# Prompt triangular inverse of the gated delta rule: one 128-block per chunk, or two 64-blocks and a correction

## The chip, the cores and the metric

One Trainium2 chip, all 8 of its cores. Each core takes one of the 8 prompt sequences (2048 tokens) and 16 of the 128 decode sequences (8 tokens each, 128 rows together) and runs the same program on them. The metric is the device time in microseconds of the slowest core.

## The reference, cut to what matters

The model is one layer with an RG-LRU branch and a gated delta rule branch. The part that is touched is the chunked delta rule, which inverts a unit triangular matrix per chunk and head by repeated squaring:

```python
kb = kc * bc[..., None]
M = jnp.where(strict, jnp.einsum('nbhik,nbhjk->nbhij', kb, kc) * decay, 0.0)
P = -M
Tinv = jnp.broadcast_to(jnp.eye(C, dtype=M.dtype), M.shape)
for _ in range((C - 1).bit_length()):
    Tinv = Tinv + jnp.einsum('nbhij,nbhjk->nbhik', Tinv, P)
    P = jnp.einsum('nbhij,nbhjk->nbhik', P, P)
u = jnp.einsum('nbhij,nbhjv->nbhiv', Tinv, vc * bc[..., None])
w = jnp.einsum('nbhij,nbhjk->nbhik', Tinv, kb * jnp.exp(gc)[..., None])
...
v_new = u_i - w_i @ S;  o_i = q_i @ S + a_i @ v_new;  S = S * exp(gl_i) + k_i.T @ v_new
```

The reference works in chunks of 64. The result doesn't depend on the chunk length, and the kernel uses chunks of 128.

## The kernel before, in words

The program has phases with a full barrier between them: input norm and scalars, the delta rule branch (`_phase_gdn`), the RG-LRU branch, the merge and the output projection. Only the delta rule phase is touched; it runs from about 130 to 1345 us.

It takes the 8 heads in 4 pairs. For a pair, three streams of work are recorded in turn: head A and head B on the prompt (`gdn_stream`, 4 segments of 512 tokens, so 4 chunks of 128 per segment), and the decode rows of both heads (`gdn_samples`). This text calls one segment of one pair a stage: 4 pairs by 4 segments are 16 stages, counted from 0. In a stage each head does, in this order: projections of v, q, k with convolution, activation and normalisation; the gate projection (tag `1proj`); transposes of k and v into `ktv`, then `kg` and `kdec` from its k half, the decay masks `gA` and `gB`, the products k k and k q in `pk2`, and from them P in `py[0]` and `aqk` (`2chunk`, to line 939); the doubling (`3dbl`); u and w (`4ubw`); the serial chain over the 4 chunks with the state (`6chain`); the output path (`7opath`).

The doubling keeps P in `py[.][:, :, 0]`, its transpose in `pt`, and the running inverse Y in `py[.][:, :, 1]`. It starts from P, transposed by PE and copied to `pt[0]` by ACT (lines 931 to 936), and Y = P + I, one POOL operation (line 937). Each iteration makes Z = P Y, which DVE adds to Y, and X = P P and B, its transpose, which ACT copies out. The iteration count is `nit` (line 943), 7 for the prompt: one first squaring, then k = 2 to 7, where the last has Z alone.

The order on each engine is made by a list scheduler (`_schedule_epoch`, line 107). It always takes the operation that can start first by its own estimates, in steps of 0.1 us, and among those the one with the longest path behind it; an operation that depends on the one just before it on its own engine counts as ready 0.12 us later, so that another is put between. Waits follow from buffers: every reader and writer of a buffer is recorded, a write waits for all earlier readers, and a read of a PSUM bank counts as a write of it. Matmuls up to the next signalled one form one unit.

Each stream has its own PSUM banks: (0, 1, 2) for head A, (4, 5, 6) for head B, (3, 7) for the decode rows. `ps()` hands a stream its banks in rotation, so the user of a bank waits for the readers of the user three calls earlier; `ps2()`, used for `pk2`, always takes the first two. In the order of calls after `pk2` come `pp` (the transposes of P), then `pX`, `pB`, then for each k `pZ`, `pX`, `pB`; so `pZ` of k = 2 has the bank that `pp` had. The matmuls of iteration k all name P, its transpose and Y of the iteration before as reads.

## Time and profile before

| | us |
|---|---|
| median of 2 runs (1981.52 to 1982.13) | 1981.82 |
| the profiled execution, its own time | 1980.24 |
| its span on the slowest core, from first to last instruction | 1978.6 |
| span of the fastest core | 1964.1 |

The profile is of the slowest core. Busy time per engine is a mean over phases with different limits, so the parts below go by stretches of the delta rule phase. PE is TensorE, PEld its weight loads, DVE VectorE, ACT ScalarE, POOL GpSimd. PEclk is the clock granted to TensorE as a share of 2.4 GHz: 1.00 is 2.4, 0.50 is 1.2, and values between are stretches that had both.

### The profile page before, as it was taken

The numbers are of one execution on the slowest core, as the hardware profiler recorded it, in microseconds if no ns is written. First come the engines' busy times: TensorE is split into PE (matmuls) and PEld (weight loads), VectorE is DVE, ScalarE is ACT, GpSimd is POOL, SyncE is SP. The second block draws the span as 40 slices with busy tenths as digits, with TensorE's granted clock in tenths as the row PEclk, the third lists the DMA queues.
The fourth block names the chain that finished last, engine by engine and source line by source line (L and its number), as shares of the span: only waits on it lengthen the run. The fifth ranks groups of instructions, "written<-read, shape, count | busy, mean of one in ns | idle before, by whom it ended". The sixth has DMA issues, their size and how long they took to land.

```text
span 1978.6 us, 32536 instructions; the slowest of 8 cores (1964.1 to 1978.6 us)
## 1 busy us (share of the span) xinstructions
PE 1298.0 (66%) x8415; PEld 740.2 (37%) x8494; DVE 1284.0 (65%) x2615; ACT 1033.4 (52%) x2193; POOL 699.1 (35%) x789
## 2 busy tenths in 40 slices
PE   1447657576665676575576575665655547999986
PEld 0424435344344344253344343442222213444432
DVE  1646885785875967857766866856999892212254
ACT  2236555565565566565566565465776761111135
POOL 1024405324124144143145034135676662222225
PEclk9768777777787787777878777878778878999988
DMA  4330010400100301001200100002001003122067
GB/s 105 96 65 1 17 28 1 71 19 1 43 1 1 78 11 29 15 1 43 33 12 9 38 1 1 17 8 44 13 15 17 11 0 65 22 44 43 1 187 247
DMA packets 42802, 72.14 MB, mean 36 GB/s; under 512 B 3479, under 2 KB 21015, under 8 KB 42395
## 3 DMA queue, kind: packets, MB, share of 16 engines
q1 hardware_dynamic: 30526, 46.42, 7.8%
q0 software_dynamic: 12096, 23.63, 7.4%
q8 instruction: 75, 1.23, 0.3%
q14 instruction: 105, 0.86, 0.2%
HBM read 74.94 MB, written 18.73 MB: 47 GB/s over the span
## 4 chain that ended last, share of the span: by engine, by line
PE 38%; issue 22%; DVE 21%; ACT 10%; POOL 5%; DMA 3%; DVEq 1%; POOLq 0%; ACTq 0%; SPq 0%
PE ps L379 36%; DVE s_gcv L410 6%; PE ps L383 2%; DVE s_lxc L410 2%; DVE s_gpy L396 2%; ACT L391 2%; DVE s_s L410 1%; DVE s_lh L740 1%; POOL s_ggB L396 1%; ACT s_gth L391 1%; ACT s_gcv L391 1%; POOL s_lbb L396 1%; DMA s_xt<-xp 1%; POOL s_ggA L396 1%; DVE s_gvn L410 1%
## 5 line engine op out<-in xcount | busy, mean ns | idle before, releaser
L379 PE MATMUL ps<-s_xn,s_gw 128*128 128x512 bf16 (+1 forms) x1246 | 311.1, 408 | 60.2 <-DVE s_s L410 17.3
L410 DVE SCALAR_TENSOR_TENSOR s_gcv<-ps,s_vecs,s_gcv 128x509 f32<-128x509 f32 (+3 forms) x360 | 225.9, 656 | 56.9 <-ACT s_gcv L391 48.0
L396 POOL TENSOR_TENSOR s_gsq<-s_gcv 128x512 bf16<-128x512 f32 (+1 forms) x80 | 81.7, 1035 | 482.7 <-DVE s_gcv L410 443.1
L379 PEld LDWEIGHTS ps<-s_xn,s_gw 128*128 128x128 bf16 x1280 | 129.9, 112 | 218.0 <-issue 144.5
L379 PE MATMUL ps<-s_gpy,s_gpt 128*128 128x128 bf16 x1568 | 165.3, 238 | 52.1 <-DVE s_gpy L396 21.1
L396 DVE TENSOR_TENSOR s_gpy<-ps,s_gpy 128x512 bf16<-128x512 f32 (+1 forms) x208 | 135.7, 659 | 93.0 <-PE ps L379 88.5
L410 DVE SCALAR_TENSOR_TENSOR s_mt<-s_ms,ps 128x512 f32<-128x512 f32 (+1 forms) x80 | 48.6, 608 | 194.5 <-PE ps L379 193.1
L391 ACT ACT_TABLE_LOAD x101 | 129.6, 1283 | 41.3 <-PE ps L379 20.2
L379 PE MATMUL ps<-s_gsq,s_onesb 128*128 128x512 bf16 (+1 forms) x79 | 37.0, 490 | 161.5 <-DVE s_gdn_out L410 134.5
L379 PEld LDWEIGHTS ps<-s_gpy,s_gpt 128*128 128x128 bf16 x1568 | 114.1, 107 | 76.8 <-issue 75.1
L391 ACT ACTIVATE s_ms<-ps 128x512 f32<-128x512 f32 (+1 forms) x80 | 42.5, 533 | 189.2 <-PE ps L379 189.2
L391 ACT ACTIVATE s_gcv<-ps,s_vecs 128x512 f32<-128x512 f32 (+1 forms) x120 | 72.5, 622 | 127.3 <-PE ps L379 72.5
L379 PE MATMUL ps<-s_xn,s_mw 128*128 128x512 bf16 (+1 forms) x628 | 122.2, 349 | 19.6 <-DMA s_mw<-winr 19.0
L415 ACT CAST s_gpy<-ps 128x512 bf16<-128x512 f32 (+1 forms) x208 | 120.0, 577 | 20.8 <-PE ps L379 18.6
L391 ACT ACTIVATE s_gth<-s_gcv 128x512 f32<-128x512 f32 (+1 forms) x120 | 64.5, 562 | 125.2 <-DVE s_gcv L410 122.2
L415 ACT CAST s_gpt<-ps 128x512 bf16<-128x512 f32 (+1 forms) x208 | 121.7, 586 | 1.2 <-PE ps L379 0.9
L379 PE MATMUL ps<-s_xn,s_lwg 128*128 128x512 bf16 (+1 forms) x312 | 79.6, 407 | 52.8 <-DVE s_lsg L410 52.4
L410 DVE SCALAR_TENSOR_TENSOR s_lxc<-s_lzp,s_vecs,s_lxc 128x512 f32<-128x512 f32 (+1 forms) x120 | 101.2, 860 | 3.3
L396 POOL TENSOR_TENSOR s_merged<-s_mt 128x512 bf16<-128x512 f32 (+1 forms) x40 | 44.3, 1107 | 152.0 <-DVE s_mt L410 150.8
L379 PE MATMUL ps<-s_gpt,s_gpy 128*128 128x128 bf16 x784 | 91.8, 246 | 3.2 <-DVE s_gpy L396 3.0
L410 DVE SCALAR_TENSOR_TENSOR s_s<-s_s,s_eglb,ps 128x128 bf16<-128x128 f32 (+1 forms) x256 | 83.8, 342 | 14.5 <-PE ps L379 9.3
L379 PEld LDWEIGHTS ps<-s_xn,s_mw 128*128 128x128 bf16 x640 | 57.7, 98 | 80.3 <-issue 20.7
(207 smaller groups left out, 3115.3 us busy)
## 6 DMA issues: line engine op xcount, KB each, us to landing
s_xt<-xp SPq DMA_DIRECT2D x16, 512.0 KB, 7.0
s_gw<-winr POOLq DMA_DIRECT2D x32, 256.0 KB, 4.9
o_sgs<-s_snew SPq DMA_DIRECT2D x32, 256.0 KB, 2.3
s_xn<-xp SPq DMA_DIRECT2D x16, 512.0 KB, 6.5
yp<-s_xn SPq DMA_DIRECT2D x16, 512.0 KB, 4.0
s_mw<-winr POOLq DMA_DIRECT2D x16, 256.0 KB, 4.5
s_lwx<-winr POOLq DMA_DIRECT2D x8, 256.0 KB, 3.6
s_lwg<-winr POOLq DMA_DIRECT2D x8, 256.0 KB, 3.8
```

Of the source, the lines that this page charges most:

```text
L379: self.S.op("pe", lambda e, o=out, l=lhsT, r=rhs, a=start, b=stop: e.matmul(o, lhsT=l, rhs=r, start=a, stop=b), reads=reads, writes=writes ...
L383: self.S.op("pe", lambda e, o=out, i=in_, d=ident: e.transpose(out=o, in_=i, identity=d), reads=reads, writes=writes, signal=signal, dur=0.12)
L391: return e.activation(out=o, in_=i, func=f, bias=b, scale=s, **kw)
L396: self.S.op(eng, lambda e, o=out, a=in0, b=in1, p=op: e.tensor_tensor(out=o, in0=a, in1=b, op=p), reads=reads, writes=writes, dur=self.edu ...
L410: e.scalar_tensor_tensor(out=o, in0=a, scalar=s, in1=b, op0=p, op1=q), reads=reads, writes=writes,
L415: self.S.op("act", lambda e, o=out, i=in_: e.copy(out=o, in_=i), reads=reads, writes=writes, dur=0.25 + _fsz(out) / 1200.0)
L740: e.tensor_tensor_scan(out=o, data0=a, data1=b, initial=i0, op0=ALU.mult, op1=ALU.add),
```

## The change

For the prompt streams (the decode rows keep their code), the strictly triangular 128 by 128 P of a chunk is cut with two constant masks: `bd64`, ones in the two 64 by 64 blocks on the diagonal, and `offur`, ones in the block off it. `w["on"]` gets the off-diagonal block, `py[0]` is masked in place. Both are transposed by PE into the same bank `pp` and copied out by two ACT copies, the off-diagonal one into the k half of `ktv`. The doubling runs with `nit` = 6. With Yd the inverse of the block-diagonal part, the full inverse is Yd plus Yd times the off-diagonal block times Yd, and `4ubw` applies the second term to the results: one product Z of the block with Yd (copied to `on`), u from Yd (copied to `sq`), w from Yd in the other orientation (copied to `vf`), and then two more groups of matmuls that add Z times these to u and to w in PSUM. The rest of the stage is the same.

```diff
+        self.bd64 = sb("bd64", [128, 128], BF16)
+        self.offur = sb("offur", [128, 128], BF16)
...
+            if not sample:
+                self.tt("pool", w["on"][:, cs, :], w["py"][0][:, cs, 0, :], mask3(self.offur), ALU.mult, [bP(0, 0), cb], [wb_["on"]])
+                self.tt("pool", w["py"][0][:, cs, 0, :], w["py"][0][:, cs, 0, :], mask3(self.bd64), ALU.mult, [bP(0, 0), cb], [bP(0, 0)])
+                for c in range(nch):
+                    self.tr(ppv[:, 512 + c * 128:512 + (c + 1) * 128], w["on"][:, c, :], self.idb[:], [wb_["on"], cb], [ppb], signal=False)
             for c in range(nch):
                 self.tr(ppv[:, c * 128:(c + 1) * 128], w["py"][0][:, c, 0, :], self.idb[:], [bP(0, 0), cb], [ppb],
                         signal=(c == nch - 1))
             self.cp("act", w["pt"][0][:, cs, :], ppv[:, 0:nch * 128].rearrange("p (c t) -> p c t", t=128), [ppb], [bT(0, 0)])
+            if not sample:
+                self.cp("act", w["ktv"][:, 0, cs, :], ppv[:, 512:512 + nch * 128].rearrange("p (c t) -> p c t", t=128), [ppb], [wb_["ktv"]])
             self.tt("pool", w["py"][1][:, cs, 1, :], w["py"][0][:, cs, 0, :], mask3(self.idb), ALU.add,
                     [bP(0, 0), cb], [bY(1, 0)])
...
-            nit = 3 if sample else 7
+            nit = 3 if sample else 6
...
+                pz_, pzb_ = self.ps()
+                for c in range(nch):
+                    self.mm(pz_[:, c * 128:(c + 1) * 128], w["ktv"][:, 0, c, :], Yd(c), True, True, [wb_["ktv"], bY(yb, 0)], [pzb_],
+                            signal=(c == nch - 1))
+                self.cp("act", w["on"][:, cs, :], v3(pz_), [pzb_], [wb_["on"]])
+                pu, pub = self.ps()
+                for c in range(nch):
+                    self.mm(pu[:, c * 128:(c + 1) * 128], Yd(c), w["ktv"][:, 1, c, :], c == 0, False, [bY(yb, 0), wb_["ktv"]], [pub],
+                            signal=(c == nch - 1), sgc=True)
+                self.cp("act", sq3, v3(pu), [pub], [wb_["sq"]])
+                pw0, pw0b = self.ps()
+                for c in range(nch):
+                    self.mm(pw0[:, c * 128:(c + 1) * 128], Yd(c), w["kg"][:, c, :], True, True, [bY(yb, 0), wb_["kg"]], [pw0b],
+                            signal=(c == nch - 1))
+                self.cp("act", vf3, v3(pw0), [pw0b], [wb_["vf"]])
+                for c in range(nch):
+                    self.mm(pu[:, c * 128:(c + 1) * 128], w["on"][:, c, :], sq3[:, c, :], False, True, [wb_["on"], wb_["sq"]], [pub],
+                            signal=(c == nch - 1), sgc=True)
+                pw2, pw2b = self.ps()
+                for c in range(nch):
+                    self.mm(pw2[:, c * 128:(c + 1) * 128], w["kg"][:, c, :], Yd(c), c == 0, False, [bY(yb, 0), wb_["kg"]], [pw2b],
+                            signal=False, sgc=True)
+                for c in range(nch):
+                    self.mm(pw2[:, c * 128:(c + 1) * 128], vf3[:, c, :], w["on"][:, c, :], False, True, [wb_["vf"], wb_["on"]], [pw2b],
+                            signal=(c == nch - 1), sgc=True)
```

## Rows read from the trace of the kernel before

**Rows 1.** The page, busy time: us, share of span, instructions.

```profile
PE 1298.0 (66%) x8415; PEld 740.2 (37%) x8494; DVE 1284.0 (65%) x2615; ACT 1033.4 (52%) x2193; POOL 699.1 (35%) x789
```

**Rows 2.** Windows: length; busy PE, PEld, DVE, ACT, POOL; PEclk; DMA share, GB/s.

```profile
150.00:1340.00 1190.00, 763.31 (x5744) 486.56 (x5775) 859.62 (x2026) 698.61 (x1557) 390.37 (x405) 0.77 0.09 20
```

**Rows 3.** Timeline of DVE, P of head A in first and last stage: start, us.

```profile
158.06 0.69 DVE L396 TENSOR_TENSOR s_gpy<-ps,s_ggB 128x512 bf16<-128x512 f32 x1
...
1304.98 0.69 DVE L396 TENSOR_TENSOR s_gpy<-ps,s_ggB 128x512 bf16<-128x512 f32 x1 [5.83 <-POOL s_ggB L396]
```

**Rows 4.** Timeline of POOL in stage 12.

```profile
1070.29 1.27 POOL L396 TENSOR_TENSOR s_ggA<-s_ggB,s_uincl 128x512 f32<-128x512 f32 x1 [1.93 <-PE ps L383]
...
1077.39 1.05 POOL L396 TENSOR_TENSOR s_ggB<-s_ggB,s_nbeta 128x512 f32<-128x512 f32 x1
1078.39 1.16 POOL L396 TENSOR_TENSOR s_gpy<-s_gpy,s_idb 128x512 bf16<-128x512 bf16 x1
1079.51 1.05 POOL L396 TENSOR_TENSOR s_gkg<-s_gktv,s_egc 128x512 bf16<-128x512 bf16 x1
1080.51 1.15 POOL L396 TENSOR_TENSOR s_gpy<-s_gpy,s_idb 128x512 bf16<-128x512 bf16 x1
1081.62 2.06 POOL L396 TENSOR_TENSOR s_gkd<-s_gktv,s_kdc 128x512 bf16<-128x512 bf16 x2
1083.63 2.06 POOL L396 TENSOR_TENSOR s_ggA<-s_uincl,s_gtok 128x512 f32<-128x512 f32 x2
```

**Rows 5.** Timeline of DVE in stage 12: P, then the adds of Z.

```profile
1075.38 0.69 DVE L396 TENSOR_TENSOR s_gpy<-ps,s_ggB 128x512 bf16<-128x512 f32 x1 [3.95 <-POOL s_ggB L396]
...
1078.61 0.69 DVE L396 TENSOR_TENSOR s_gpy<-ps,s_ggB 128x512 bf16<-128x512 f32 x1 [1.75 <-POOL s_ggB L396]
...
1083.32 1.36 DVE L396 TENSOR_TENSOR s_gpy<-ps,s_gpy 128x512 bf16<-128x512 f32 x2
1085.31 1.36 DVE L396 TENSOR_TENSOR s_gpy<-ps,s_gpy 128x512 bf16<-128x512 f32 x2 [0.63 <-PE ps L379]
...
1092.82 0.69 DVE L396 TENSOR_TENSOR s_gpy<-ps,s_gpy 128x512 bf16<-128x512 f32 x1 [0.17 <-PE ps L379]
...
1093.94 0.68 DVE L396 TENSOR_TENSOR s_gpy<-ps,s_gpy 128x512 bf16<-128x512 f32 x1
```

**Rows 6.** Timeline of DVE, second add of the doubling, first and last stage.

```profile
168.16 0.69 DVE L396 TENSOR_TENSOR s_gpy<-ps,s_gpy 128x512 bf16<-128x512 f32 x1 [0.29 <-PE ps L379]
...
1311.08 1.36 DVE L396 TENSOR_TENSOR s_gpy<-ps,s_gpy 128x512 bf16<-128x512 f32 x2 [3.22 <-POOL s_gkd L396]
```

**Rows 7.** Timeline of ACT in stage 12: copies of the doubling, then w.

```profile
1086.84 0.59 ACT L415 CAST s_gpy<-ps 128x512 bf16<-128x512 f32 x1
1087.32 0.59 ACT L415 CAST s_gpt<-ps 128x512 bf16<-128x512 f32 x1
...
1095.25 0.59 ACT L415 CAST s_gwT<-ps 128x512 bf16<-128x512 f32 x1
```

**Rows 8.** Timeline of PE in stage 12: groups of four matmuls.

```profile
1079.45 0.58 PE L383 MATMUL ps<-s_idb,s_gpy 128*128 128x128 bf16 x4 [2.85 <-DVE s_gpy L396]
1079.83 0.63 PE L379 MATMUL ps<-s_gpy,s_gpt 128*128 128x128 bf16 x4
1080.26 0.63 PE L379 MATMUL ps<-s_gpt,s_gpy 128*128 128x128 bf16 x4
...
1094.78 0.38 PE L379 MATMUL ps<-s_gpy,s_gkg 128*128 128x128 bf16 x4 [0.51 <-DVE s_gpy L396]
1094.99 0.39 PE L379 MATMUL ps<-s_gktv,s_gpy 128*128 128x128 bf16 x4
```

**Rows 9.** Windows of stage 12, columns as in the second group: start of doubling, doubling.

```profile
1077.00:1084.00 7.00, 4.30 (x49) 4.01 (x49) 3.73 (x10) 4.37 (x10) 7.00 (x8) 0.76 0.01 2
1084.00:1094.00 10.00, 7.44 (x119) 6.75 (x120) 7.35 (x14) 9.92 (x21) 1.69 (x2) 1.00 0.09 28
```

**Rows 10.** Tile gcT, decode convolution on DVE: ns min/median/max, first and last start.

```profile
L410 DVE SCALAR_TENSOR_TENSOR s_gcv<-s_gcT,s_vecs,s_gcv x72: 236/270/1166, 143.1 to 1153.7; 128x48 f32<-128x48 f32 x24, 128x32 f32<-128x32 f32 x24, 128x16 f32<-128x16 f32 x24
```

More of the change, by code:

```diff
@@ L371, in ps2, with mm @@
         return self.pst[i // 2], [self.psb[i], self.psb[i + 1]]
-    def mm(self, out, lhsT, rhs, start, stop, reads, writes, signal=None):
+    def mm(self, out, lhsT, rhs, start, stop, reads, writes, signal=None, sgc=False):
         if signal is None:
@@ L378, in mm @@
             d *= 4
-        self.S.op("pe", lambda e, o=out, l=lhsT, r=rhs, a=start, b=stop: e.matmul(o, lhsT=l, rhs=r, start=a, stop=b),
-                  reads=reads, writes=writes, signal=signal, dur=d)
+        if sgc:
+            fn = lambda e, o=out, l=lhsT, r=rhs, a=start, b=stop: e.matmul(o, lhsT=l, rhs=r, start=a, stop=b, skip_group_check=True)
+        else:
+            fn = lambda e, o=out, l=lhsT, r=rhs, a=start, b=stop: e.matmul(o, lhsT=l, rhs=r, start=a, stop=b)
+        self.S.op("pe", fn, reads=reads, writes=writes, signal=signal, dur=d)
     def tr(self, out, in_, ident, reads, writes, signal=True):
@@ L514, in _consts @@
             self.asel(t[:], t[:], pat, op, 0, cm, [cb], [cb])
+        self.bd64 = sb("bd64", [128, 128], BF16)
+        self.offur = sb("offur", [128, 128], BF16)
+        self.memset("pool", self.bd64[:], 0.0, [cb])
+        self.memset("pool", self.bd64[0:64, 0:64], 1.0, [cb])
+        self.memset("pool", self.bd64[64:128, 64:128], 1.0, [cb])
+        self.memset("pool", self.offur[:], 0.0, [cb])
+        self.memset("pool", self.offur[0:64, 64:128], 1.0, [cb])
         self.selT = sb("selT", [16, 128])
@@ L980, in gdn_stream @@
             S.tag = "4ubw"
-            pu, pub = self.ps()
-            pw2, pw2b = self.ps()
-            for c in range(nch):
-                self.mm(pu[:, c * 128:(c + 1) * 128], w["py"][yb][:, c, 1, :], w["ktv"][:, 1, c, :], True, True,
-                        [bY(yb, 0), wb_["ktv"]], [pub], signal=(c == nch - 1))
-            for c in range(nch):
-                self.mm(pw2[:, c * 128:(c + 1) * 128], w["kg"][:, c, :], w["py"][yb][:, c, 1, :], True, True,
-                        [bY(yb, 0), wb_["kg"]], [pw2b], signal=(c == nch - 1))
+            if sample:
+                pu, pub = self.ps()
+                pw2, pw2b = self.ps()
+                for c in range(nch):
+                    self.mm(pu[:, c * 128:(c + 1) * 128], w["py"][yb][:, c, 1, :], w["ktv"][:, 1, c, :], True, True,
+                            [bY(yb, 0), wb_["ktv"]], [pub], signal=(c == nch - 1))
+                for c in range(nch):
+                    self.mm(pw2[:, c * 128:(c + 1) * 128], w["kg"][:, c, :], w["py"][yb][:, c, 1, :], True, True,
+                            [bY(yb, 0), wb_["kg"]], [pw2b], signal=(c == nch - 1))
+            else:
+                Yd = lambda c: w["py"][yb][:, c, 1, :]
+                sq3 = w["sq"][:, 0:n].rearrange("p (c t) -> p c t", t=128)
+                vf3 = w["vf"][:, 0:n].rearrange("p (c t) -> p c t", t=128)
+                pz_, pzb_ = self.ps()
[3 more added lines that the diff above has]
+                self.cp("act", w["on"][:, cs, :], v3(pz_), [pzb_], [wb_["on"]])
+                pu, pub = self.ps()
+                for c in range(nch):
[10 more added lines that the diff above has]
+                            signal=(c == nch - 1), sgc=True)
+                pw2, pw2b = self.ps()
+                for c in range(nch):
+                    self.mm(pw2[:, c * 128:(c + 1) * 128], w["kg"][:, c, :], Yd(c), c == 0, False, [bY(yb, 0), wb_["kg"]], [pw2b],
+                            signal=False, sgc=True)
+                for c in range(nch):
+                    self.mm(pw2[:, c * 128:(c + 1) * 128], vf3[:, c, :], w["on"][:, c, :], False, True, [wb_["vf"], wb_["on"]], [pw2b],
+                            signal=(c == nch - 1), sgc=True)
```

## Prediction

> **What bounds the kernel now.** I read the page's busy times first: no engine is above 66% of the span [rows 1]. In the windows view of the delta rule phase it is no different: in 1190 us DVE is busy 72%, PE 64%, ACT 59%, POOL 33% [rows 2]. So no engine is full over the phase, and what a change is worth there is a question of which work follows which. The timeline of DVE shows the rhythm: P of head A is made 16 times, at 158.06 in stage 0 and at 1304.98 in stage 15 [rows 3], so a stage lasts (1304.98 - 158.06) / 15 = 76.5 us. Heads A and B run side by side through the same steps, and within a head the three banks in rotation leave almost no room for one step to pass another. I therefore count how far the change moves the end of u and w in a stage, and multiply by 16.
>
> I take stage 12 as the pattern, where the decode rows disturb little. POOL is the first thing to look at: from 1070.29 it works without a gap through masks, `kg`, Y = P + I and `kdec` to 1083.68, and then does `gA` for the next segment [rows 4]. DVE waits for it at both heads' P, 3.95 us at A and 1.75 us at B [rows 5]. Then comes the doubling: the adds of the two heads come in couples 1.99 us apart, the last two at 1092.82 and 1093.94 [rows 5]. In one such interval ACT makes four copies, 0.48 from one start to the next [rows 7], and in the window of the doubling it is busy 9.92 of 10.00 us [rows 9]: ACT sets the pace there. At the end the last add is done at 1094.62, PE starts the two groups of w and u at 1094.78 [rows 8], and the copy of w starts at 1095.25 [rows 7], 0.63 us after the add.
>
> **The change, part by part.** Per stage it takes away, for two heads, one iteration: 24 matmuls, 4 ACT copies, 2 DVE adds. It adds 4 POOL masks, 8 transposes, 8 ACT copies (the transposed block, `on`, `sq`, `vf` for each head) and 32 matmuls. Over a stage that is 4 ACT copies and 8 matmuls (besides the transposes) more, not less. None of these sums decides by itself, since the engines have room; the places do.
>
> (a) *The iteration.* Where both heads run in step it is one interval, -1.99 us [rows 5].
>
> (b) *The masks on POOL.* No row shows these two operations, but Y = P + I has their form, two bf16 inputs of 512 elements, one of them a 128-wide constant read four times: 1.16 and 1.15 us, and 1.12 from its start to the next [rows 4]. Four of them are 4 x 1.12 = 4.5 us more of POOL in a stretch that has no gap. Their direct effect is small for B: P of B must pass two masks, 2.3 us, but Y = P + I no longer stands ahead, 1.1 us saved, and eight transposes instead of four cost some 0.4 us more (a group of four takes 0.38 at 2.4 GHz, 0.63 at 1.2 [rows 8]): together +1.6 us. That is the lower end.
>
> The upper end comes from a new wait. The copy of the transposed block writes the k half of `ktv`, so it must wait until POOL has read it for `kg` and `kdec`. The same copy holds the bank `pp`, and that bank is the one that Z of k = 2 gets. So Z of k = 2 now waits for `kg` and `kdec` as well as for Y = P + I; before, neither was needed until u and w (1094.78 [rows 8]) or the chain behind them. Behind Z is everything: its add writes Y, and the matmuls of k = 3 name Y as a read; only X and B of k = 2 can go ahead. In effect the doubling of both heads starts when the whole POOL block is through. Before, in stage 12 the block ended at 1083.68, 8.3 us after P of A [rows 4, 5]. Then it ends at 8.3 + 4.5 = 12.8, and after some 0.55 us for the last wait and a group of matmuls (0.63 at most [rows 8]) the second head's first add starts at 13.4. Before, the second head's first add came 10.1 us after P of A in stage 0, and in stage 15 at 1311.08 + 0.68 - 1304.98 = 6.8 [rows 3, 6]; the mean of all 16 stages is 9.5. So +3.9 us; in stage 12 itself (8.6) it would be +4.8. I take +3.9, since kg and kdec sit behind the masks by the scheduler's own rule: their path is shorter.
>
> (c) *What the wait gives back.* X and B of k = 2 and their four copies are done during the wait. So the first interval isn't four ACT copies but two DVE adds, 1.36 us [rows 5] instead of 1.99: -0.6 us. The same lull hides the two extra copies of the transposed block; were it not there, they would cost 2 x 0.48 = 1.0 us in a stretch where ACT is full [rows 7].
>
> (d) *u and w.* Before, 0.63 us from the add to the start of the copy of w. Now, for a head alone: Z group and `on` at +0.42 (the start of the copy is 0.26 us behind the start of its own group [rows 7, 8]), `sq` and `vf` follow at 0.48 each, `vf` ends at 0.42 + 0.96 + 0.59 = 1.97, the last group follows and the copy of w starts at 2.35: +1.7 us. But the heads end 1.1 us apart [rows 5] and have eight ACT copies between them; for the second, its three start behind the first's at about +0.8 instead of +0.42, and w of the first comes between: copy of w at some 3.1, +2.5 us. For both, DVE's u waits no longer than w. I take +2.2; were PE at 1.2 GHz, four groups on the path add 4 x 0.25 = 1.0, so up to +3.2.
>
> (e) *Hidden or nothing.* The 8 transposes and the 8 extra matmuls are covered by the wait of (b) and by the copies of (d); groups of four start 0.21 us apart at 2.4 GHz and 0.43 at 1.2 [rows 8], so without that cover they cost 0.8 to 1.7 us a stage. The reuse of `on`, `sq`, `vf` adds no wait: each is next written in the following segment, behind the chain. By the count of calls `pp` shared a bank with `pk2` in two stages of three, and its transposes waited for `aqk` there; with one iteration less the count is a multiple of three and this is gone, but the masks now stand in the same place. The masks' constants are made once.
>
> Sum per stage: -1.99 + 3.9 - 0.6 + 2.2 = +3.5; times 16 = +56 us. Against the profiled execution's own 1980.2 this is 2036; the median of the runs shown is 1.6 higher. I predict **2036 us**. For the range: the low end has +1.6 in (b), nothing in (c), +2.0 in (d): +1.6 a stage, 26 us, 2006. The high end has stage 12's +4.8, no (c), +3.2 in (d): +6.0, 96 us, 2076.
>
> **Two rules weighed.** In the window where the doubling starts, PE idles 2.85 us for P of B and the granted clock falls to 0.76; the groups behind it take 0.63 instead of 0.38 us, and in the next window it is 1.00 [rows 8, 9]. The Trainium skill ("TensorE: Matmul & The Clock Gate", Part 1) says the clock is half when PE has been idle and full after it has been busy; the trace agrees. The wait of (b) makes such an idle time longer, which is a rival below.
>
> Then DVE: the decode convolution's operations on two SBUF tensors take 270 ns in the median but up to 1166 [rows 10]. The Trainium skill ("GPSIMD Engine Reference", 1. Specifications) says that GpSimd shares its SBUF ports with VectorE, and that an operation with two SBUF inputs contends. By that rule more POOL time slows such operations; in the doubling DVE's adds have one input in PSUM and are 0.69 beside POOL or not [rows 5].
>
> **The rivals.** *The POOL hold does not show* (the scheduler fits `kg` and `kdec` in early, or the decode rows end last in any case): then -1.99, the masks' +1.6 and (d)'s +2.0 remain, +1.6 a stage: 2006. For it: in stage 12 `kg` of one head does run between two dependent masks. Against: POOL has no gap from 1070.29 on, so what goes early pushes something else late. *Faster*: one mechanism, POOL done before the second head's Z would come anyway, so that the whole interval is won, while the copies of (d) lie under the other head: -1.99 x 16 = -32, and what the two adds leave free on DVE, at most 2 x 0.69 x 16 = 22, on top: 1926 to 1948. It decides where the block plus 0.55 ends before the 9.5 us of now, so the four masks would have to cost POOL no more than 0.7 us together, not 4.5. *The clock*: PE leaves the longer wait at 1.2 GHz and stays there; 24 matmuls at the low rate are 6 groups x 0.43 = 2.6 us [rows 8] an interval instead of 1.99, for three or four intervals +2.2 a stage: +36 over the forecast, 2072. *Contention*: of the 18 decode operations of a pair [rows 10], if all fell beside POOL and on the path, 18 x 0.9 x 4 = 65 us more; I see room for three in 4.5 us, 11 us: 2047.
>
> **How the numbers follow.** My forecast 0.56, the hold that does not show 0.25, faster 0.04, the clock 0.10, contention 0.05. The range from 2004 to 2076 holds all but the faster case and some of the edges of the others, 8 in 10. A change of 2% is 39.6 us, about what a measurement of this kernel can tell from none; the border is 2021. Of the forecast about a fifth lies below it, and nearly all of the second case: same 0.32, slower 0.64, faster 0.04.
>
> **What would show it.** Right: POOL's block from the first `gA` to `kdec` some 4.5 us longer; the wait before the first add named for POOL or for the copy into `ktv`, and that add 13 us after P of A; five couples of adds a stage instead of six; three copies between the last add and w, which starts 2.4 to 3.1 us behind it; the stage at about 80 us. Wrong: the first add at 10 or 11 us, or a stage that gets its time back in the chain or the projections, because something there ended last that I did not see.

## The result and the profile after

The changed kernel takes 2086.9 us in the median of all runs, the kernel before 1981.7 beside it; the ratio, made as all ratios here without the runs in which one die fell to a lower clock, is 1.0524, 95% interval 1.0511 to 1.0536, or +104 us. The direction was forecast, the size was not: 2036 us, and a range that ended at 2076.

The profiled execution took 2086.9 us by its own time. Its page, busy time, and the window of the delta rule phase, which answer to [rows 1] and [rows 2]:

```profile
PE 1362.3 (65%) x8750; PEld 772.2 (37%) x8750; DVE 1255.6 (60%) x2583; ACT 1066.9 (51%) x2261; POOL 773.9 (37%) x858
```

```profile
150.00:1340.00 1190.00, 758.16 (x5603) 481.80 (x5601) 777.40 (x1849) 676.92 (x1497) 439.04 (x449) 0.75 0.09 20
```

POOL has 74.8 us more work, ACT 33.5, DVE 28.4 less, and still no engine is full. The granted clock in the window is 0.75, before 0.77. So the loss is again one of what follows what. The timeline of DVE, P of head A in the first and the last stage, answers to [rows 3]:

```profile
157.42 0.69 DVE L399 TENSOR_TENSOR s_gpy<-ps,s_ggB 128x512 bf16<-128x512 f32 x1
...
1400.45 0.69 DVE L399 TENSOR_TENSOR s_gpy<-ps,s_ggB 128x512 bf16<-128x512 f32 x1 [5.83 <-POOL s_ggB L399]
```

A stage lasts (1400.45 - 157.42) / 15 = 82.9 us instead of 76.5. That is +6.4, and 16 times that is 102 of the 104 us. Where in the stage they lie, I worked out from the timelines of both kernels as means over the stages 0 to 14, which another stage follows, in us after P of head A. The trace leaves buffer numbers out; which head an operation belongs to follows from the order in which the kernel issues its operations on each engine.

| | before | after | |
|---|---|---|---|
| last Y = P + I ends on POOL | 5.4 | 12.5 | +7.1 |
| second head's first add starts | 9.9 | 14.7 | +4.7 |
| last add ends | 21.1 | 23.7 | +2.6 |
| last copy of w ends | 22.4 | 27.7 | +5.3 |
| P of the next stage | 76.5 | 82.9 | +6.4 |

(Differences are of the unrounded means, here and below.) Stage 8 is close to the mean and shows each step; its P of head A is at 821.19. First the timeline of POOL, as in [rows 4]:

```profile
822.19 1.04 POOL L399 TENSOR_TENSOR s_gkg<-s_gktv,s_egc 128x512 bf16<-128x512 bf16 x1
823.20 1.04 POOL L399 TENSOR_TENSOR s_ggB<-s_ggB,s_nbeta 128x512 f32<-128x512 f32 x1
824.20 1.15 POOL L399 TENSOR_TENSOR s_gon<-s_gpy,s_offur 128x512 bf16<-128x512 bf16 x1
825.31 1.05 POOL L399 TENSOR_TENSOR s_gkd<-s_gktv,s_kdc 128x512 bf16<-128x512 bf16 x1
826.32 1.15 POOL L399 TENSOR_TENSOR s_gon<-s_gpy,s_offur 128x512 bf16<-128x512 bf16 x1
827.43 2.26 POOL L399 TENSOR_TENSOR s_gpy<-s_gpy,s_bd 128x512 bf16<-128x512 bf16 x2
829.64 1.10 POOL L399 TENSOR_TENSOR s_gkg<-s_gktv,s_egc 128x512 bf16<-128x512 bf16 x1
830.71 1.04 POOL L399 TENSOR_TENSOR s_gkd<-s_gktv,s_kdc 128x512 bf16<-128x512 bf16 x1
831.71 2.25 POOL L399 TENSOR_TENSOR s_gpy<-s_gpy,s_idb 128x512 bf16<-128x512 bf16 x2
```

The block ends 12.8 us after P of A, as forecast, but in another order: before, `kdec` came last and Y = P + I ahead of it [rows 4]; now both Y = P + I come last, behind the four masks and behind `kg` and `kdec` of both heads. Next PE, the products of k = 2 (X, B and Z for the first head, then for the second), and DVE, the adds behind them; they answer to [rows 8] and [rows 5]:

```profile
833.22 0.38 PE L382 MATMUL ps<-s_gpy,s_gpt 128*128 128x128 bf16 x4 [0.27 <-issue]
833.44 0.39 PE L382 MATMUL ps<-s_gpt,s_gpy 128*128 128x128 bf16 x4
833.66 0.39 PE L382 MATMUL ps<-s_gpy,s_gpt 128*128 128x128 bf16 x4
834.33 0.38 PE L382 MATMUL ps<-s_gpy,s_gpt 128*128 128x128 bf16 x4 [0.28 <-ACT s_gktv L418]
834.55 0.39 PE L382 MATMUL ps<-s_gpt,s_gpy 128*128 128x128 bf16 x4
834.77 0.39 PE L382 MATMUL ps<-s_gpy,s_gpt 128*128 128x128 bf16 x4
```

```profile
834.16 0.69 DVE L399 TENSOR_TENSOR s_gpy<-ps,s_gpy 128x512 bf16<-128x512 f32 x1 [4.32 <-PE ps L382]
...
835.47 0.68 DVE L399 TENSOR_TENSOR s_gpy<-ps,s_gpy 128x512 bf16<-128x512 f32 x1
...
842.19 1.38 DVE L399 TENSOR_TENSOR s_gpy<-ps,s_gpy 128x512 bf16<-128x512 f32 x2 [0.17 <-PE ps L382]
843.73 0.69 DVE L399 TENSOR_TENSOR s_gpy<-ps,s_gpy 128x512 bf16<-128x512 f32 x1 [0.16 <-PE ps L386]
```

Nothing of k = 2 ran ahead: the first head's products start at 833.22, 0.38 after its Y (the first of the two, ending about 832.84), the second head's at 834.33, 0.37 after its own (833.96). (Its row names the copy into `ktv`, which ended at 834.24, only because that was the last thing ACT had done; X needs only the casts before that.) And there are two groups in front of the one whose result the second add waits for, 834.33 and 834.55 ahead of 834.77. The copy of the second head's off block into `ktv` is here:

```profile
833.60 0.64 ACT L418 COPY s_gktv<-ps 128x512 bf16<-128x512 bf16 x1
```

It starts 1.85 us after `kdec` is done (831.75), so in this stage it doesn't wait for it; what the hold did is to put `kg` and `kdec` ahead of Y = P + I in POOL's row. Last, ACT between the last adds and w, which answers to the last of [rows 7]:

```profile
844.19 0.59 ACT L418 CAST s_gon<-ps 128x512 bf16<-128x512 f32 x1 [0.51 <-PE ps L382]
844.67 0.59 ACT L418 CAST s_gvf<-ps 128x512 bf16<-128x512 f32 x1
845.15 0.60 ACT L418 CAST s_gon<-ps 128x512 bf16<-128x512 f32 x1
845.63 0.62 ACT L418 CAST s_gvf<-ps 128x512 bf16<-128x512 f32 x1
846.11 1.12 ACT L418 CAST s_gsq<-ps 128x512 bf16<-128x512 f32 x2
847.06 0.65 ACT L418 CAST s_gwT<-ps 128x512 bf16<-128x512 f32 x1
...
847.80 0.66 ACT L418 CAST s_gwT<-ps 128x512 bf16<-128x512 f32 x1
```

The two heads' copies interleave. The first head's last add ends at 843.57 and its copy of w starts at 847.06, 3.5 us later; for the second it is 844.42 and 847.80, 3.4. Before, in stage 12, it was 1.1 for the first head and 0.63 for the second.

### The profile page after: what moved, and what is told of

Read it like the earlier page. It is cut to its first block, busy times and chain, and to the rows that moved or that the text cites. A ratio compares the mean times of both kernels' runs of the same rounds, so it can differ in the third digit from the quotient of the medians.

```text
span 2085.4 us, 33353 instructions; the slowest of 8 cores (2067.0 to 2085.4 us)
## 1 busy us (share of the span) xinstructions
PE 1362.3 (65%) x8750; PEld 772.2 (37%) x8750; DVE 1255.6 (60%) x2583; ACT 1066.9 (51%) x2261; POOL 773.9 (37%) x858
## 3 DMA queue, kind: packets, MB, share of 16 engines
q8 instruction: 77, 1.26, 0.2%
## 4 chain that ended last, share of the span: by engine, by line
PE 36%; issue 22%; DVE 18%; ACT 10%; POOL 8%; DMA 5%; DVEq 1%; POOLq 0%; ACTq 0%; SPq 0%
PE ps L382 33%; DVE s_gcv L413 6%; DVE s_lxc L413 2%; ACT L394 2%; PE ps L386 2%; DVE s_s L413 1%; POOL s_lbb L399 1%; POOL s_ggB L399 1%; PE ps L380 1%; ACT s_gcv L394 1%; DVE s_lh L750 1%; POOL s_gpy L399 1%; DMA yp<-s_xn 1%; ACT s_gth L394 1%; DMA s_wout<-wout 1%
## 5 line engine op out<-in xcount | busy, mean ns | idle before, releaser
L382 PE MATMUL ps<-s_xn,s_gw 128*128 128x512 bf16 (+1 forms) x1280 | 324.7, 417 | 67.1 <-DVE s_stg_gc L421 33.7
L399 DVE TENSOR_TENSOR s_gpy<-ps,s_gpy 128x512 bf16<-128x512 f32 (+1 forms) x176 | 113.8, 654 | 155.7 <-PE ps L382 152.2
L382 PE MATMUL ps<-s_gpy,s_gpt 128*128 128x128 bf16 x1312 | 145.9, 244 | 58.0 <-ACT s_gpt L418 19.6
L382 PEld LDWEIGHTS ps<-s_gpy,s_gpt 128*128 128x128 bf16 x1312 | 98.7, 109 | 84.9 <-issue 81.3
L418 ACT CAST s_gpy<-ps 128x512 bf16<-128x512 f32 (+1 forms) x176 | 101.9, 579 | 28.8 <-PE ps L382 27.1
L418 ACT CAST s_gpt<-ps 128x512 bf16<-128x512 f32 (+1 forms) x176 | 103.4, 588 | 0.6 <-PE ps L382 0.4
L399 DVE TENSOR_TENSOR s_gkq<-s_gcv,s_grt 128x512 bf16<-128x512 f32 (+1 forms) x80 | 54.1, 709 | 57.0 <-ACT s_grt L394 57.0
L413 DVE SCALAR_TENSOR_TENSOR s_s<-s_s,s_eglb,ps 128x128 f32<-128x128 f32 (+1 forms) x256 | 74.1, 342 | 22.9 <-PE ps L382 21.8
```

The source lines that it names most:

```text
L382: fn = lambda e, o=out, l=lhsT, r=rhs, a=start, b=stop: e.matmul(o, lhsT=l, rhs=r, start=a, stop=b)
L399: self.S.op(eng, lambda e, o=out, a=in0, b=in1, p=op: e.tensor_tensor(out=o, in0=a, in1=b, op=p), reads=reads, writes=writes, dur=self.edu ...
L413: e.scalar_tensor_tensor(out=o, in0=a, scalar=s, in1=b, op0=p, op1=q), reads=reads, writes=writes,
L418: self.S.op("act", lambda e, o=out, i=in_: e.copy(out=o, in_=i), reads=reads, writes=writes, dur=0.25 + _fsz(out) / 1200.0)
```

## The experiments

Times are medians of the same runs that make the ratios (for the changed kernel 2085.0 us). Not all kernels ran on the same chip, so each ratio is to the kernel before on its own chip, and a gain or loss in us is a difference of two ratios times 1981.7.

**What the parts cost.** Three kernels take one part away each.

`no_masks`: the two masking operations per head go, so that the doubling works on the unmasked block (and the result is another one).

```diff
-                self.tt("pool", w["on"]..., mask3(self.offur), ALU.mult, ...)
-                self.tt("pool", w["py"][0][:, cs, 0, :], ..., mask3(self.bd64), ALU.mult, ...)
```

> The changed kernel without the two masks on POOL (P goes into the doubling unmasked, and its transpose stands in for that of the off-diagonal block, so the result of the prompt is another one); all other work is as in the changed kernel. Theory (POOL sets the start of the doubling): 4 masks of 1.12 us fall out of a stretch without a gap, 4.5 us a stage, 72 us: 2015 us. Rival (the longer stage comes from the correction and from ACT copies in the doubling): no more than 20 us of the 105 go, above 2065.

2007.7 us, ratio 1.013 [1.011, 1.015]: the masks carry 78 us, three quarters of the loss. Its POOL in stage 8 (P of head A at 782.33):

```profile
786.35 1.05 POOL L399 TENSOR_TENSOR s_gkg<-s_gktv,s_egc 128x512 bf16<-128x512 bf16 x1
787.35 1.05 POOL L399 TENSOR_TENSOR s_gkd<-s_gktv,s_kdc 128x512 bf16<-128x512 bf16 x1
788.36 2.27 POOL L399 TENSOR_TENSOR s_gpy<-s_gpy,s_idb 128x512 bf16<-128x512 bf16 x2
```

Without the masks the block ends 8.3 us after P of A, and `kg` and `kdec` still stand ahead of Y = P + I. So this order comes from the copy into `ktv`, which has to come after both and is still there; it isn't the masks that make it.

`no_corr`: u and w straight from the block-diagonal inverse, as the kernel before does it from the full one; the second term is left out.

```diff
-            if sample:
+            if True:
```

> The changed kernel with u and w made as before, from the block-diagonal inverse alone (the correction by the off-diagonal block is left out, its transposes and their copies stay). Theory: the end of the doubling to the end of w's copy was 1.3 us and is 4.0 in the changed kernel, and goes back to 1.3: 2.7 x 16 = 43 us, 2044. Rival: the chain behind it is bound by something else (the decode rows, DVE) and swallows it: above 2070.

2038.5 us, ratio 1.032 [1.023, 1.041]. The interval is wide because one of the four runs took 2067; the other three, at 2038.0 to 2039.0, are 1.028 times the 1982.4 of the kernel before beside them. By these the correction is worth (1.0524 - 1.028) x 1981.7 = 48 us, 3.0 a stage; with the fourth run it would be 40. The stages settle it: even in the profile of the run with 2067 a stage lasts 79.8 us, 3.0 less than in the changed kernel.

`nit6`: the kernel before with one doubling less and nothing else.

```diff
-            nit = 3 if sample else 7
+            nit = 3 if sample else 6
```

> The kernel before with 6 iterations in place of 7 for the prompt (the last doubling of the series is left out) and nothing else. Theory: one couple of adds less, 1.99 us a stage, 32 us: 1950 us. Rival: the decode rows or the projections end last, and the time stays within 10 us of 1982.

1955.1 us, ratio 0.9863 [0.9846, 0.988]: -27 us, 1.7 a stage. In its timelines the last add ends 19.1 us after P of A instead of 21.1, so the doubling itself gives the whole interval of 2.0, and 0.3 is lost again after it. The three parts make 78 + 48 - 27 = 99 of the 104 us; the transposes and copies of the off block, and what the parts do to each other, are the rest.

**The waits in front of the doubling.** `own_buf`: the transposed off block gets a buffer of its own, so its copy no longer waits for the readers of `ktv`.

```diff
-                self.cp("act", w["ktv"][:, 0, cs, :], ppv[:, 512:...], [ppb], [wb_["ktv"]])
+                self.cp("act", w["ofT"][:, cs, :], ppv[:, 512:...], [ppb], [wb_["ofT"]])
```

> The changed kernel, with the transposed off-diagonal block copied into a buffer of its own instead of the k half of ktv; nothing is left out. Theory (the hold): the copy's wait for kg and kdec puts them ahead of Y = P + I on POOL, and without it three of the four fall behind, 3 x 1.03 us of POOL less before the first add, 3 us a stage, 48 us: 2038 us, first add about 10 us after P of A. Rival (the masks' own path): the transposes of P stand at 8 to 10 us after P of A whatever follows, so the first add stays at 12 to 13 us and the time above 2070.

2068.4 us, ratio 1.044 [1.042, 1.0461]: 17 us, next to the rival's number. The hold that I had put at the centre is worth 1.0 us a stage. Its POOL in stage 8 (P of head A at 813.62), and then PE, the transposes of the second head's P and its X of k = 2, show why so little:

```profile
817.07 2.28 POOL L399 TENSOR_TENSOR s_gon<-s_gpy,s_offur 128x512 bf16<-128x512 bf16 x2
819.29 2.27 POOL L399 TENSOR_TENSOR s_gpy<-s_gpy,s_bd 128x512 bf16<-128x512 bf16 x2
821.51 2.33 POOL L399 TENSOR_TENSOR s_gpy<-s_gpy,s_idb 128x512 bf16<-128x512 bf16 x2
823.79 2.05 POOL L399 TENSOR_TENSOR s_gkd<-s_gktv,s_kdc 128x512 bf16<-128x512 bf16 x2
```

```profile
822.71 0.63 PE L386 MATMUL ps<-s_idb,s_gpy 128*128 128x128 bf16 x4
...
826.12 0.38 PE L382 MATMUL ps<-s_gpy,s_gpt 128*128 128x128 bf16 x4
```

`kdec` is behind Y again, as before the change. But Y is no longer what the doubling waits for: X of k = 2 starts 2.3 us after it (823.84), and at least 1.3 us after it in all 32 cases of the run. It waits for the first squaring, and that for P's transposes, which stand behind all four masks (to 821.56), not behind the two of their own head. Means over the stages, second head, us after P of head A:

| | before | after | `own_buf` | `true_reads` | `own_true` | `no_masks` |
|---|---|---|---|---|---|---|
| transposes of its P start | 4.5 | 8.3 | 7.8 | 8.3 | 7.7 | 4.2 |
| last copy of the first squaring ends | 8.2 | 12.2 | 11.4 | 12.0 | 11.3 | 8.1 |
| its Y = P + I ends | 5.4 | 12.5 | 9.7 | 12.6 | 9.6 | 8.1 |
| its first add starts | 9.9 | 14.7 | 12.9 | 13.9 | 12.8 | 10.5 |

So the masks delay two things that the doubling needs: P's transposes, by 3.3 to 3.8 us, and Y. In the changed kernel both come at nearly the same time, 12.2 and 12.5, and taking the hold off Y brings the first add forward by 1.8 us only, to where the transposes hold it.

`true_reads`: the products X and B no longer name Y among what they read. They read P and its transpose alone; Y only shares their list.

```diff
-                                rdb, [pXb], signal=(c == nch - 1))
+                                rdb[:2], [pXb], signal=(c == nch - 1))
```

and the same for B.

> The changed kernel in which the squarings X and B of an iteration no longer name Y among what they read (they don't read it), so that they may go ahead of Y = P + I; nothing left out. Theory (the gain that the forecast counted, 0.6 us a stage, failed because X and B of k = 2 wait for Y = P + I through that name): 10 us come back, 2076 us, and the four copies of k = 2 stand ahead of the first add. Rival (P's transposes come so late behind the masks that there is nothing to run ahead with): within 4 us of 2086.

2067.2 us, ratio 1.0424 [1.0407, 1.0442]: 20 us, twice what I gave it. The two Y = P + I on POOL and the products of k = 2 on PE in its stage 8 (X, B and Z of the first head, then of the second):

```profile
828.45 2.26 POOL L399 TENSOR_TENSOR s_gpy<-s_gpy,s_idb 128x512 bf16<-128x512 bf16 x2
```

```profile
829.65 0.38 PE L382 MATMUL ps<-s_gpy,s_gpt 128*128 128x128 bf16 x4 [0.37 <-ACT s_gpt L418]
829.87 0.39 PE L382 MATMUL ps<-s_gpt,s_gpy 128*128 128x128 bf16 x4
830.09 0.39 PE L382 MATMUL ps<-s_gpy,s_gpt 128*128 128x128 bf16 x4
830.63 0.38 PE L382 MATMUL ps<-s_gpy,s_gpt 128*128 128x128 bf16 x4
830.85 0.39 PE L382 MATMUL ps<-s_gpt,s_gpy 128*128 128x128 bf16 x4
831.23 0.38 PE L382 MATMUL ps<-s_gpy,s_gpt 128*128 128x128 bf16 x4
```

The second head's X now starts at 830.63, 0.08 before its Y is done (830.71), where in the changed kernel it came 0.37 after it. The wait on the name was real, and my own front section had stated that the matmuls of an iteration all name Y. It is in every round, not only the first: in the changed kernel no X from k = 3 on starts sooner than 0.36 us after DVE's add of the round before; here 45 of the 96 start sooner than 0.30, 21 of them before that add ends. Of the 1.2 us a stage, 0.8 are won up to the second head's first add and 0.5 in the rounds behind it.

`own_true`: both edits together.

> The changed kernel with both edits that free its doublings from waits: the transposed off block is copied into a buffer of its own (alone it gave 17 us, 2070.2), and the products on X and B no longer name Y among what they read (alone it gave 20 us, 2067.2). Nothing is left out. If the two waits are separate (the first makes the second add of a head late, the second makes the second round of products late), the gains add: 2087 - 17 - 20 = 2050 us, 2045 to 2055. If both only shorten the same wait, that of the doublings for the last operations of GpSimd, the better one decides and little comes on top: 2060 to 2067 us.

2057.9 us, ratio 1.0381: between the two, but with a wide interval [1.0312, 1.0451] that holds both. Against the changed kernel the single edits take 0.84 and 1.00 points of the ratio, both together 1.43. The stages tell more: they are 0.9 us shorter with the one edit, 1.2 with the other, 1.9 with both. The two waits are mostly separate, and together 28 of the 104 us; the masks themselves remain. The second head's first add comes no sooner than with `own_buf` alone (12.8 against 12.9): with the hold gone, Y = P + I is not waited for, and what the name still costs lies in the rounds.

`dve_masks`: the same masks on DVE instead of POOL.

```diff
-                self.tt("pool", w["on"][:, cs, :], ..., mask3(self.offur), ALU.mult, ...)
-                self.tt("pool", w["py"][0][:, cs, 0, :], ..., mask3(self.bd64), ALU.mult, ...)
+                self.tt("dve", w["on"][:, cs, :], ..., mask3(self.offur), ALU.mult, ...)
+                self.tt("dve", w["py"][0][:, cs, 0, :], ..., mask3(self.bd64), ALU.mult, ...)
```

> The changed kernel with its two masks on DVE in place of POOL, nothing left out. Theory (POOL's time and its queue are the price of the masks): without the masks the kernel took 2008.6; on DVE they are two more operations ahead of the transposes, 0.3 to 0.7 us each if DVE is free to run, so 1 to 1.5 us a stage come back: 2022 to 2035 us. Rival (the masks' place in the path is the price, whatever the engine, since two SBUF inputs run beside POOL's block at the 1.1 us that the longest decode convolution operations took): 2.2 us a head and more, 2045 us or above.

2050.5 us, ratio 1.0342 [1.0315, 1.0368]: the rival's case. POOL is freed of 4.5 us a stage, but only 2.3 come back, since DVE pays for the masks too. Its DVE and POOL in stage 8:

```profile
801.15 0.54 DVE L399 TENSOR_TENSOR s_gon<-s_gpy,s_offur 128x512 bf16<-128x512 bf16 x1
...
804.81 1.26 DVE L399 TENSOR_TENSOR s_gon<-s_gpy,s_offur 128x512 bf16<-128x512 bf16 x1
...
806.60 0.66 DVE L399 TENSOR_TENSOR s_gpy<-s_gpy,s_bd 128x512 bf16<-128x512 bf16 x1
```

```profile
800.15 1.25 POOL L399 TENSOR_TENSOR s_ggB<-s_ggB,s_ustr 128x512 f32<-128x512 f32 x1
...
804.57 1.22 POOL L399 TENSOR_TENSOR s_gkg<-s_gktv,s_egc 128x512 bf16<-128x512 bf16 x1
805.76 1.22 POOL L399 TENSOR_TENSOR s_gkd<-s_gktv,s_kdc 128x512 bf16<-128x512 bf16 x1
```

The same mask takes 0.54 or 1.26 us. The last section comes back to these six rows.

**The correction.** `corr_dve`: one of the three copies per head (`sq`) on DVE.

```diff
-                self.cp("act", sq3, v3(pu), [pub], [wb_["sq"]])
+                self.cp("dve", sq3, v3(pu), [pub], [wb_["sq"]])
```

> The changed kernel with one of the three copies of the correction, that of u into sq, on DVE in place of ACT; nothing left out. Theory (the correction's price is the six copies of both heads in a row on ACT, which each head waits through): two copies of 0.48 us less in the row, 1.0 us a stage, 16 us: 2070 us. Rival (the price is the row of dependent matmul groups, or DVE is no freer than ACT there): within 5 us of 2086.

2068.6 us, ratio 1.0445 [1.0422, 1.0467], as expected. Its ACT at the same place:

```profile
832.51 0.58 ACT L418 CAST s_gon<-ps 128x512 bf16<-128x512 f32 x1 [0.51 <-PE ps L382]
...
834.42 1.34 ACT L418 CAST s_gwT<-ps 128x512 bf16<-128x512 f32 x2
```

From the first `on` to w it is 1.9 us instead of 2.9 (847.06 - 844.19): two copies fewer in the row, 2 x 0.48, and 16 us / 16 = 1.0 a stage in the time. So w waits for ACT's row of six copies.

**The change without its masks.** `fold`: the block-diagonal mask goes into the constant from which the decay mask of P is made, the off block is a product of half size on DVE straight from PSUM, and its transposed copy goes into an idle buffer.

```diff
-            um, usm, lm = ... else (self.uincl, self.ustr, self.lstr)
+            um, usm, lm = ... else (self.uincl, self.ustrd, self.lstr)
+            self.tt("pool", w["gO"][0:64, ...], w["gA"][0:64, cs, 64:128], nbeta..., ALU.mult, ...)
+                self.tt("dve", w["of"][0:64, cs, 64:128], pk4[0:64, :, 0, 64:128], w["gO"][0:64, cs, :], ALU.mult, ...)
```

> The changed kernel with the two masks on POOL replaced: the decay mask that P is made with already has the two 64-blocks only, so P comes out block-diagonal, and one half-size DVE operation takes the off-diagonal block from PSUM (its factor is one half-size POOL operation off the path); the transposed block goes to a buffer that is idle then, not to ktv. Nothing is left out. Theory (three prices that add up: masks and their hold +76, correction +46, iteration -27): only the last two stay, 1982 + 46 - 27 = 2001 us, 1995 to 2010. Rival (the shorter start uncovers another limit, ACT's copies or the decode rows): 2020 or above.

2014.4 us, ratio 1.0164 [1.0143, 1.0186]: between the two, 71 us better than the change and 32 worse than before. The last Y ends at 5.7 us after P of A (before 5.4), the second head's first add comes at 10.6 (before 9.9), and add to w is still 4.1 us. Even with its masks almost free the change loses, since the correction (+48) costs more than the iteration gives (-27), and the later first add takes some 10 us more.

**The same waits in the kernel before.** If X and B wait for a name there too, the kernel before can gain. `b_true_reads` has the edit of `true_reads`. `b_pref` multiplies two constant factors of `gB` ahead of time, so that P waits for one POOL operation fewer. `b_pref_true` has both.

```diff
+                self.tt("pool", w["nu"][:, cs, :], mask3(usm), bc(self.nbeta), ALU.mult, ...)
...
+                self.tt("pool", w["gB"][:, cs, :], w["gB"][:, cs, :], w["nu"][:, cs, :], ALU.mult, ...)
```

> The kernel before, in which X and B of an iteration don't name Y as a read. Theory: ACT's copies set the pace of the doubling there, the start and the end stay, within 6 us of 1982. Rival (as in the changed kernel, where the same edit gave 20 us, the squarings wait for Y = P + I and for DVE's adds): 1962 to 1972.

> The kernel before, in which the product of the strict mask and -beta is made a segment ahead, so that one POOL operation instead of two stands between the decay and P. Theory (POOL sets P): P of A 1.0 us and P of B up to 2.1 us earlier, 1.0 to 1.6 us a stage, 16 to 26 us: 1956 to 1966. Rival (ACT's pace takes it back): above 1975.

> The kernel before with two of the three edits of the combined kernel (1936.7 us): the factors of the first round made ahead, and the products on X and B without Y among what they name as read; no bank turn is skipped. Nothing is left out. If the three edits only add, 1982 - 8 - 9 = 1965 us, 1960 to 1970. If the skip has no part in the combined gain and these two strengthen each other: 1937 us, 1932 to 1945.

They took 1973.4, 1973.9 and 1949.8 us, ratios 0.9958 [0.9942, 0.9973], 0.996 [0.9944, 0.9976] and 0.9824 [0.9782, 0.9866]: -8, -8 and -35 together. The first lies between its two cases, the second just short of the rival, the third is far better than the sum and not as good as the other case. What the name costs here is not the wait for Y = P + I: X of k = 2 starts 3.0 us after it in the mean. It is the rounds: of the 128 X from k = 3 on, 115 start 0.30 to 0.40 us after DVE's add of the round before, and in `b_true_reads` 60 start sooner than that. The prediction had ACT's copies set the pace of the doubling; they were not alone. The stage means say more on the sum. With `b_pref` P comes 2.3 us sooner after the last normalisation of k and q (4.8 instead of 7.1 us), but the last add then ends 22.6 us after P, not 21.1. With both edits P comes 2.1 sooner, and the last add ends at 20.9. So each wait hides part of what the other costs; why the rounds get longer when P comes sooner was not tried.

Four kernels ask whether the turn of the PSUM banks is a third wait. `b_phase` skips two turns ahead of the output path, `b_phase2` skips two between P and the first X; `b_all` and `b_all2` add these skips to `b_pref_true`.

```diff
+            if not sample:
+                self.ps(), self.ps()
```

> The kernel before, in which two calls of the bank rotation are skipped per segment, so that the transposes of P never share a bank with the products that DVE still reads. Theory: 0.8 to 1.0 us in ten of 16 stages, 8 to 10 us: 1972. Rival: the second head's P comes late anyway (POOL), so within 3 us of 1982.

> The kernel before with two turns of the three PSUM banks of the doublings skipped between the last product of P and the first product of X of every round, so that the product of P of one round and the following one don't fall on a bank that is still being read; all work, its order in the program and the number of turns per round (a multiple of three) stay. Nothing is left out. If the turn of the banks is what made the combined kernel (1936.7 us) so much faster than its parts (-8, -8 and, with the skip at another place, +33), this gives 8 us or more: 1972 us or less. If the banks don't hold the doublings up: within 3 us of 1982.

> The kernel before with three edits on what the study showed to set the start of the doubling: the product of the strict mask and -beta is made a segment ahead, so that one POOL operation instead of two stands between the decay and P; two calls of the bank rotation are skipped per segment, so that the transposes of P never share a bank with the products that DVE still reads; X and B don't name Y as a read. Nothing is left out. Theory: P of A 1.0 us and P of B 2.1 us earlier, and 0.8 us in ten of 16 stages at the transposes: 1.5 to 2.5 us a stage, 1942 to 1958 us. Rival (ACT's pace in the doubling or the decode rows take it back): 1975 or above.

> The kernel before with the factors of the first round made ahead, the products on X and B without Y among what they name as read, and the skip of two bank turns inside the round (in place of the one ahead of the output path, which the combined kernel at 1936.7 us has). Nothing is left out. If the combined gain comes from the turn of the banks in the doublings, this does as well: 1950 us or less. If it came from the place of the output path among the other work, which that other skip moved: no better than without a skip, some 1965 us.

`b_phase` missed: 2015 us, ratio 1.0169 [1.0147, 1.0191]. With its skip the output path came forward (in the stage means its last product on DVE ends at 43.9 us instead of 59.5), I think because it now took its turn of the banks ahead of the next projections; that this costs the 33 us is not shown. `b_phase2`, free of that, took 1979.6 us, ratio 0.9981 [0.9966, 0.9995]: -4 us, so by itself the turn of the banks in the doubling holds next to nothing up. On top of the other two it gives 8 us: `b_all2` 1941.2 us, ratio 0.9784 [0.9746, 0.9822]. `b_all`, the first of these four to be tried, has the skip that alone cost 33 us and still the lowest time, 1936.2 us, ratio 0.9764 [0.9744, 0.9785], 2.4% below the kernel before and below the 1942 to 1958 expected; its interval overlaps that of `b_all2`. Why one place of the skip costs alone and gives in company stays open: every edit lets the list scheduler lay out the whole stage anew, and no run here holds that order fixed.

## Why the prediction was wrong

The steps against the means over the stages:

| step | forecast | measured | from |
|---|---|---|---|
| (b) second head's first add | +3.9 | +4.7 | 9.94 to 14.67 |
| (a) and (c), that add to the last | -2.6 | -2.1 | 11.14 to 9.01 |
| (d) last add to w | +2.2 | +2.7 | 1.3 to 4.0 |
| behind w | 0 | +1.1 | 54.1 to 55.2 |
| sum | +3.5 | +6.4 | |

No single term makes the miss of 2.9 us a stage; all four are short on the same side. (The prediction had the second head's first add at 9.5 before; by head it is 9.7 over all 16 stages and 9.9 over these 15.) The high end of the range had +6.0 a stage. The first three rows, +5.3 together, stay below that; the time behind w, which had no term, carries the result out of the range.

**(a)** was right in size: `nit6` gives 2.0 us in the doubling and 1.7 in the stage, against 1.99.

**(b)** is the step whose mechanism failed. The end of the POOL block was right to half a microsecond (12.8 forecast, 12.5 in the mean), and each mask costs what its neighbour did. The page's group of POOL:

```profile
L399 POOL TENSOR_TENSOR s_gon<-s_gpy,s_offur 128x512 bf16<-128x512 bf16 x32 | 36.6, 1154 | 0.3 <-DVE s_gpy L399 0.3
L399 POOL TENSOR_TENSOR s_gpy<-s_gpy,s_bd 128x512 bf16<-128x512 bf16 x32 | 36.5, 1156 | 0.0
```

What failed is what I made of that block. First, "their direct effect is small", +1.6. The sum let P of B pass its own two masks and took 1.1 off, for Y = P + I that no longer stood ahead of it. In `own_buf`, which has no hold, the second head's first add is 2.9 us later than before (9.9 to 12.9). The transposes of its P start 3.3 us later, since they come behind the masks of both heads, and P itself gains only 0.4 us (3.1 to 2.8 us after P of A). The time is 2068 us where the rival *the POOL hold does not show* had 2006. So the hold, my main mechanism, is worth 17 us, and the masks, which I had taken for nearly harmless without it, are most of the rest of the 78. That +3.9 came close to +4.7 is in part luck: the hold was put at 2.3 of it and gave 1.8, the masks alone at 1.6 and gave 2.9. The low end of the range was built on the +1.6, and the prediction gave a quarter of the chance to a case that the runs put at 2068.

Second, I had an add 0.55 us after the block's end; it came 2.15 us after it in the mean (1.1 to 2.2 in all but two stages, 6.3 and 3.6 in those). PE starts the second head's X 0.8 us after Y, X and B take 0.7 ahead of Z, and the add starts 0.6 after Z. The sentence that broke is "only X and B of k = 2 can go ahead": they name Y as a read, and Y = P + I is the block's last operation, so they run after the wait, ahead of Z on PE. `true_reads` takes the name away and the second head's first add comes at 13.9 instead of 14.7.

**(c)** did not come, for the same reason: no products of k = 2 ran ahead, so the first interval was not shortened by 0.6. From the second head's first add to the end of its last there were five intervals and one add of 0.7 us in 11.1 us, and four and one add in 9.0 after: 2.1 each, before and after. The -2.1 is one interval less and nothing else.

**(d)** was mis-sized: +2.7 between the marks, 3.0 a stage by `no_corr`. I let the second head's row start 0.8 us after its add and the first head's copies all go first. The scheduler shuffled the two, `on` `vf` `on` `vf` `sq` `sq`, so each head waits for all six and in stage 8 w starts 3.4 to 3.5 us behind its add, where I had 2.35 and 3.1. `corr_dve` shows that this row is in the path: two copies fewer in it are 1.0 us less.

**(e)** Behind w there was no term at all: "I therefore count how far the change moves the end of u and w". It is +1.1 us a stage, 18 us, and enough to leave the range. It does not lie in the chain: its last update of the state ends 18.5 us after w before and 18.7 after. The other 0.9 us lie behind it, in the output path and the next projections. Stage by stage the difference runs from -5.8 to +9.4 us, and the experiments have 53.6 to 55.6 us there (`no_masks` the one, `own_true` the other), so it looks like the scheduler's new order of the whole stage and not like one late operation. What in it is late was not tried and stays open.

The other rivals. *The clock*: windows of stage 8, as in [rows 9], at the start of the doubling and in it:

```profile
822.00:834.00 12.00, 6.79 (x61) 5.50 (x61) 5.32 (x14) 6.42 (x14) 12.00 (x13) 0.55 0.14 44
834.00:844.00 10.00, 7.41 (x108) 6.09 (x108) 8.37 (x18) 8.58 (x18) 1.98 (x2) 1.00 0.46 131
```

In the longer wait the granted clock falls to 0.55, but the doubling behind it has 1.00: PE doesn't stay at 1.2 GHz. By the rule weighed in the prediction (the Trainium skill, "TensorE: Matmul & The Clock Gate", Part 1) it recovers once PE is busy, and the trace agrees. *Contention*: the decode convolution's operations, as in [rows 10], have the same median, and nearly the same longest time:

```profile
L413 DVE SCALAR_TENSOR_TENSOR s_gcv<-s_gcT,s_vecs,s_gcv x72: 234/270/1209, 142.9 to 1183.3; 128x48 f32<-128x48 f32 x24, 128x32 f32<-128x32 f32 x24, 128x16 f32<-128x16 f32 x24
```

So they are not where this kernel lost its time; a contention with POOL shows where the masks were on DVE (last section). *Faster* had its point in the POOL block ending no later than 9.5 us after P of A less 0.55; it ended at 12.5.

## What to carry to other kernels

An operation put into the row of an engine that feeds a loop is paid for by everything that comes behind it in that row: here P's transposes and Y = P + I came behind the masks of both heads, not behind those of their own. Follow each thing that the loop waits for through that row, and price the case "without the extra wait" with the same care, since the range hangs on it. A stretch that the change doesn't touch can still move when a scheduler lays out the whole: leave room for it in the range (here 1.1 us of a stage's 6.4). Before you write that something runs ahead during a wait, look up what it is recorded as reading; a name in a shared list is a wait, and here it was worth 20 us in the changed kernel and 8 in the kernel before. A cut in the number of rounds (27 us) is easily outweighed by one serial correction behind the loop (48 us). And two waits can hide each other: -8 and -8 alone were -35 together, so try them together before you drop either.

## What the runs showed of the hardware

A DVE operation with two SBUF inputs waits for the POOL instruction that is running. In the six rows of `dve_masks`, the DVE masks that start at 801.15, 804.81 and 806.60 end at 801.69, 806.07 and 807.26; the POOL instructions in progress at their starts end at 801.40, 805.79 and 806.98. Each mask ends 0.28 or 0.29 us after the POOL instruction does, whether 0.25 or 0.98 us of that instruction were left. It is so for all 64 masks of that run: each ends 0.28 to 0.34 us after a POOL instruction. The Trainium skill ("Trainium Architecture — The Big Picture", What this means for kernel authors) calls the port pair that DVE and GpSimd share "an exclusive lock (not a bandwidth split)"; these rows agree, on DVE's side. POOL pays too, though less: `kg` takes 1.22 us beside the masks on DVE, and 1.04 and 1.10 in stage 8 of the changed kernel. So an elementwise operation on two SBUF tensors that is moved from POOL to DVE is not free of POOL while POOL is busy; the adds of the doubling, with one input in PSUM, took 0.68 to 0.69 us throughout.
